# A two-layer hybrid denoising step: latent attention's up-projections as split-operand products, filter and spectrum steps among the first modulation rows, late output blocks rounded one block sooner

## What was changed

Latent attention's weights come as eleven tiles per layer of the common stream (four and two for the queries, four for the keys, one for the values), and are split like all others; `depth` gives how many blocks of 128 rows a tile has. The normalised inputs are split as well: ScalarE writes `kv_hi` and `q_hi` in step `mb`, VectorE `kv_lo` and `q_lo` in the new step `clo`, and step `cc` does both for the cached tokens. The four products run as three passes each. Steps `mb` change places, a path product stands between `cc` and `mv`, and some ScalarE copies of the query are merged.

In the first layer filter and spectrum steps (`filt`, `fdft`) stand among and behind the modulation rows (`pmrow`, `pmod`), ahead of the transposes `ht`. The filter tables are loaded ahead of all modulation weights, the spectrum tables ahead of the last three, and `x` behind them.

At the end of a layer the tiles of `woa` are rounded one block sooner, and a few VectorE steps behind them change places.

```diff
         p = [("pmod", g) for g in range(4)]
         f = [("ffn", 0), ("ffn", 1)] + [("filt", t) for t in range(NT)] + [("fdft", i) for i in range(5)]
         rows = [("pmrow", g) for g in range(4)]
-        s = [("lam", 0)] + f[:1] + rows[:1] + f[1:2] + rows[1:2] + p[:1] + rows[2:3] + p[1:2] + f[2:4] + rows[3:] + p[2:3]
-        s += f[4:5] + p[3:] + start_steps([], {2: f[5:6], 4: f[6:7]})
-        s += [("conv", 0), ("conv", 1), ("fdft", 0), ("fdft", 1), ("conv", 2), ("fdft", 2), ("conv", 3), ("fdft", 3), ("fdft", 4)]
+        s = [("lam", 0)] + f[:3] + rows[:2] + p[:1] + f[3:4] + p[1:2] + rows[2:3] + f[4:5] + p[2:3] + rows[3:] + f[5:6] + p[3:] + f[6:10]
+        s += start_steps([], {})
+        s += [("conv", c) for c in range(CT)] + f[10:]
     else:
         f = [("filt", t) for t in range(NT)]
...
     s += [("dasq", 3), ("dqkv", 0), ("dams", 3), ("dqkv", 1), ("dart", 0), ("dqkv", 2)] + [("dab", h) for h in range(DAH)]
     s += [("dqkv", 3), ("mms", 0), ("dqkv", 4), ("kr", 0), ("mms", 1)]
     p = path_steps(1)
-    s += p[:1] + [("mrt", 0)] + p[1:3] + [("mb", 0), ("mb", 1)] + p[3:] + [("cc", 0), ("sc", 0)]
+    s += p[:1] + [("mrt", 0)] + p[1:2] + [("mb", 1), ("mb", 0)] + p[2:3] + [("clo", 1), ("cc", 0)] + p[3:] + [("clo", 0), ("sc", 0)]
     s += [("mv", i) for i in range(3)]
 
...
         s += [gate] + mods.loads() + [branch] + mods.take(MOD_MERGE[l][d])
     last = l == DEPTH - 1
     between = [[], [("xt", 0)], [("xt", 1)], [("xt", 2)], [("xt", 3)], [("xta", 4)], [("xta", 5)], [("xta", 6)],
-               [("xta", 7), ("lna", 0)], [("xtb", 4), ("lnx", 0)], [("xtb", 5), ("lnx", 1)], [("xtb", 6), ("lnx", 2)]]
+               [("xta", 7), ("lna", 0)], [("xtb", 4), ("lnx", 0)], [("xtb", 5), ("lnx", 1)], [("xtb", 6)]]
     if not last:
         between[7].append(("nhigh", 0))
         between[8] = [("xta", 7), ("nhigh", 1), ("lna", 0)]
         between[9] += [("nlam", 0), ("nexp", 0)]
-        between[10] += [("nlow", 1), ("nexp", 1)]
+        between[10] += [("nexp", 1)]
     for n, (step, behind) in enumerate(zip([("wo", d) for d in range(4)] + [(half, d) for half in ("woa", "wob") for d in range(4, KD)], between)):
         s += [step] + behind + mods.take(MOD_OUT[l][n])
         if not last:
             s += {3: [("nffn", 0)], 4: [("nsin", 0)], 6: [("nffn", 1)], 7: [("nsin", 1)]}.get(n, [])
-    return s + [("xtb", 7), ("lnb", 0)] + [("lnb", 1), ("lnx", 3), ("lnx", 4)]
+    return s + [("xtb", 7), ("lnb", 0), ("lnx", 2), ("lnb", 1), ("lnx", 3), ("lnx", 4)] + [("nlow", 1)] * (not last)
 
 
...
     if kind == "mbranch":
         return [("br", i)]
+    if kind in ("mqn", "mqr"):
+        return [("uq", i + 4 * (kind == "mqr"))]
+    if kind == "mk" or (kind == "mv" and i == 0):
+        return [("u" + kind[1], i)]
     return [("out", i)] if kind in ("wo", "woa") else []
...
 NSPLIT = len(SPLIT)
 SPLIT_AT = {step: n for n, step in enumerate(SPLIT)}
+
+
+def depth(kind):
+
+    return {"mbranch": CT, "mqn": 3, "mqr": 3, "mk": 2}.get(kind, KD)
 
...
     "dab": lambda h: [("da_n", h + 1)],
     "dqkv": lambda i: [("c_raw", i + 1)],
     "kr": lambda i: [("kr_raw", 1)],
-    "cc": lambda i: [("cc_ready", 2)],
+    "cc": lambda i: [("c_lo", 2)],
+    "clo": lambda i: [],
     "mms": lambda i: [("m_ms", i + 1)],
-    "mb": lambda i: [("c_ready", i + 1)],
+    "mb": lambda i: [("c_ready", 2 - i)],
     "sc": lambda i: [("sc_ready", 1)],
     "mv": lambda i: [("mv_ready", i + 1)],
...
         for n, (a, b) in list(enumerate(zip(places, places[1:])))[1:]:
             near = b - a <= 2 or (SPLIT[n][0] == "conv" and b - a <= 3) or SPLIT[n] == ("qk", 0)
-            table[l, steps[a if near else a + 1][0]] = n + 2
+            if n + 2 < NSPLIT and SPLIT[n + 2][0] == "woa":
+                table[l, steps[places[n - 1] + 1][0]] = n + 2
+            else:
+                table[l, steps[a if near else a + 1][0]] = n + 2
         table[l, STEPS[l].index(("inv", 4))] = SPLIT_AT["qk", 2] + 1
         early = SPLIT_AT["conv", 8]
...
         ckv = area(work, 4480, 2, NKEY)
         Vm = area(work, 6016, 6, 512)
         mkT = area(work, 9088, 2, NKEY)
-        wukv = area(work, 10624, 2, 1024)
-        mq_lat = [area(work, off, LAT) for off in (12672, 12672 + NTOK, 11136)]
-        mq_ctx = [area(work, off, CTX) for off in (12672 + LAT, 12672 + NTOK + LAT, 20480)]
-        rq, rq_ctx = area(work, 12160, LAT), area(work, 18048, CTX)
+        mq = [area(work, off, NTOK) for off in (12672, 12672 + NTOK, 10624)]
+        mq_lat, mq_ctx = [q[:, 0:LAT] for q in mq], [q[:, LAT:NTOK] for q in mq]
+        rq_all = area(work, 11264, NTOK)
+        rq, rq_ctx = rq_all[:, 0:LAT], rq_all[:, LAT:NTOK]
+        kv_hi = [sb(f"kv_hi{k}", [128, NKEY], f32r, over=work_at + 4 * off) for k, off in enumerate((11904, 18048))]
+        kv_lo = sb("kv_lo", [128, 2, NKEY], f32r, over=work_at + 4 * 4480)
+        q_hi = sb("q_hi", [128, 3, NTOK], f32r, over=work_at + 4 * 18816)
+        q_lo = sb("q_lo", [128, 3, NTOK], f32r, over=work_at + 4 * 2560)
         Em = [area(work, 13952, NTOK), area(work, 13952 + NTOK, NTOK), raw[:, 0, 0:NTOK]]
         PTm = area(work, 15232, NT, LAT)
         PTmc = area(work, 17792, 2, 128)
-        wuq = area(work, 18176, 3, 768)
         sqm = area(work, 0, 3, NTOK)
         stc = area(work, 1920, KVL + MR)
+        new_kv = area(work, 2240, 2, CTX)
         msm = area(work, 12672, HALF)
         cc = area(work, 17216, KVL)
...
 
 
-        N_CONSTS, N_SMALL, N_FILTER, N_DA, N_ML = 2, 2, 2, 3, 4
+        N_CONSTS, N_SMALL, N_FILTER, N_DA, N_ML = 2, 2, 2, 3, 2
 
         @block.sync
...
                 if g >= NW:
                     lb, sb_, ib, (kb, _) = STREAM[g - NW]
                     sp.wait_ge(*after("w_lo", lb, SPLIT_AT[sb_, ib] + 1))
-                src = A[{"in": "w_in", "br": "w_branch", "out": "w_out"}[kind]][l, n]
+                src = A[{"in": "w_in", "br": "w_branch", "out": "w_out", "uq": "mla_uq", "uk": "mla_uk", "uv": "mla_uv"}[kind]][l, n]
                 sp.dma_start(W[:, g % NW, 0:src.shape[1], :], src).then_inc(w_here[g % NW], 16)
 
...
                 sp.dma_start(lnb, A["ln_b"][l].partition_broadcast(128)).then_inc(ln_here, 16)
 
             layer_tables(0, 0)
-            for g in range(2):
+            layer_tables(0, 1)
+            for g in range(NP):
                 first_modulation(g)
-            layer_tables(0, 1)
-            for g in range(2, NP):
+            layer_tables(0, 2)
+            for g in range(NP, KD):
                 first_modulation(g)
             load_x(0)
-            for g in range(NP, KD):
-                first_modulation(g)
             weight(0)
             weight(1)
-            layer_tables(0, 2)
             sp.wait_ge(c_rows, 1)
             sp.dma_start(c_silus, crow).then_inc(c_saved, 16)
...
                     if (kind, i) == ("dqkv", 3):
                         sp.wait_ge(*filled(l, "dams", 3))
                         sp.wait_ge(store_k, 48 * (l + 1))
-                        for dst, src in ((wuq, A["mla_w_uq"][l].rearrange("(k p) n -> p k n", p=128)),
-                                         (wukv, A["mla_w_ukv"][l].rearrange("(k p) n -> p k n", p=128)),
-                                         (cc, A["cache_mla_ckv"][0, l]), (ckr, A["cache_mla_krope"][0, l])):
+                        for dst, src in ((cc, A["cache_mla_ckv"][0, l]), (ckr, A["cache_mla_krope"][0, l])):
                             sp.dma_start(dst, src).then_inc(ml_here, 16)
                     if (kind, i) == ("mbranch", KD + 2):
...
                     elif kind == "sc":
                         pe.wait_ge(*freed(l, kind, i))
                         ps = slot(l, kind, i)
-                        pe.wait_ge(*after("c_ready", l, 2))
+                        pe.wait_ge(*after("c_hi", l, 2))
                         for c in range(2):
-                            transpose(ps[:, 128 * c:128 * c + 128], ckv[:, c, LKEY:NKEY])
+                            transpose(ps[:, 128 * c:128 * c + 128], new_kv[:, c])
                         transpose(ps[:, 512:512 + MR], krs[:, LAT:NTOK], MR).then_inc(full_of(l, kind, i), 1)
                     elif kind == "mv":
+                        n = SPLIT_AT["mv", 0]
                         if i == 0:
-                            pe.wait_ge(*after("cc_ready", l, 2))
+                            pe.wait_ge(*after("c_lo", l, 2))
+                            pe.wait_ge(*after("w_hi", l, n + 1))
+                            pe.wait_ge(*after("w_lo", l, n + 1))
                         pe.wait_ge(*freed(l, kind, i))
                         ps = slot(l, kind, i)
+                        wide_h, wide_l = [w[:, n % 2].rearrange("p (k a) n -> p k (a n)", k=2) for w in (Wh, Wl)]
                         for b in range(2):
-                            t = 2 * i + b
+                            t, out = slice(256 * i + 128 * b, 256 * i + 128 * b + 128), ps[:, 512 * b:512 * b + 512]
                             for k in range(2):
```

(106 more changed lines are left out.)

## The program it belongs to

```python
mod = (jax.nn.silu(c) @ w_mod[l] + b_mod[l])[:, None, :]      # shift, scale, gate
h = x * (1 + scale) + shift
proj = h @ p['w_in'][l]                                       # inputs of the branches, paths, merge
filt = hyena_filters(n, ...)                                  # two sine layers, w3, times exp(-t * exp(log_decay))
y_hy = hyena(hy_in, conv_w, conv_b, filt, skip)               # convolutions through a Fourier transform
c_q = rms_norm(mla_dq, p['mla_q_norm'][l])                    # 384 wide
qm = (c_q @ p['mla_w_uq'][l]).reshape(b, n, MLA_HEADS, MLA_NOPE + MLA_ROPE)     # 8 heads, 64 + 32
c_kv = rms_norm(mla_dkv, p['mla_kv_norm'][l])                 # 256 wide
ckv_all = jnp.concatenate([ctx_ckv, c_kv], axis=1)            # 128 cached tokens ahead
kv = (ckv_all @ p['mla_w_ukv'][l]).reshape(b, -1, MLA_HEADS, MLA_NOPE + MLA_V)  # 8 heads, 64 + 64
y_mla = mla_attention(q_nope, q_rope, kv[..., :MLA_NOPE], kr_all, kv[..., MLA_NOPE:])
br = jnp.stack([y_hy, y_da, y_mla], axis=2) * jax.nn.silu(paths.reshape(b, n, N_BRANCH, BR_W))
merged = jnp.sum(jax.nn.sigmoid(merge) * jnp.einsum('blni,nid->blnd', br, p['w_branch'][l]), axis=2)
x = layer_norm(ALPHA * x + gate * (merged @ p['w_out'][l]), p['ln_g'][l], p['ln_b'][l])
```

## The kernel as it stood

| | us |
|---|---|
| median of three runs | 1925.38 (1922.63 to 1925.43) |
| profiled execution, its own time | 1925.0 |
| its span in the trace | 1923.2 |
| TensorE matmul busy | 1802.9 (94%) |
| VectorE busy | 1125.5 (59%) |
| ScalarE busy | 670.4 (35%) |
| GpSimd busy | 451.7 (23%) |

### Profiler output for the unedited kernel

One profiled execution on the slowest core, in us unless ns is written; L12 is line 12 of the kernel. 1 busy time (PEld: TensorE's weight loads), 2 busy tenths in 40 slices (PEclk: granted clock), 3 DMA queues, 4 the chain that ended last, 5 costly groups with the idle time before them and its releaser, 6 DMA issues.

```text
span 1923.2 us, 27833 instructions
## 1 busy us (share of the span) xinstructions
PE 1802.9 (94%) x11336; PEld 1572.3 (82%) x11336; DVE 1125.5 (59%) x1606; ACT 670.4 (35%) x1159; POOL 451.7 (23%) x208
## 2 busy tenths in 40 slices
PE   4999999999999999999989999999999999999997
PEld 3788799877786777899876969997879677779996
DVE  4689894445343444377877989925434343434755
ACT  3434312434234444321263342234433344442222
POOL 0100033222231111367300001322122211115561
PEclk8999999999999999999999999999999999999999
DMA  8111122211210111353621112221122011014431
GB/s 347 44 55 34 33 89 71 60 40 51 105 50 26 34 34 39 114 198 115 245 88 33 56 33 78 77 61 46 38 72 99 22 37 33 30 48 142 164 111 66
DMA packets 48622, 150.01 MB, mean 78 GB/s; under 512 B 9386, under 2 KB 11050, under 8 KB 47728
## 3 DMA queue, kind: packets, MB, share of 16 engines
q1 hardware_dynamic: 44896, 134.09, 20.3%
q10 hardware_dynamic: 3600, 14.16, 2.2%
HBM read 141.63 MB, written 6.59 MB: 77 GB/s over the span
## 4 chain that ended last, share of the span: by engine, by line
PE 66%; DVE 23%; issue 4%; ACT 4%; DMA 2%; POOL 1%; SPq 0%; ACTq 0%; DVEq 0%; POOLq 0%
PE PS L817 15%; PE PS L818 14%; PE PS L822 14%; PE PS L889 4%; PE PS L878 3%; PE PS L1140 2%; PE PS L923 2%; PE PS L920 2%; PE PS L1073 2%; PE PS L902 2%; DVE MG L1779 1%; DVE Wl L1546 1%; DVE st L1525 1%; DMA pmod_w<-in_w_mod 1%; PE PS L1129 1%
## 5 line engine op out<-in xcount | busy, mean ns | idle before, releaser
L1958 POOL TENSOR_TENSOR Wl<-W,Wh 128x1024 fp32r<-128x1024 f32 (+1 forms) x156 | 350.3, 2247 | 1291.9 <-ACT Wh L1193 1234.7
L817 PE MATMUL PS<-Hh,Wh 128*128 128x320 f32 x2048 | 613.5, 314 | 20.8 <-ACT Wh L1193 12.3
L818 PE MATMUL PS<-Hl,Wh 128*128 128x320 f32 x2048 | 604.9, 310 | 0.0
L817 PEld LDWEIGHTS PS<-Hh,Wh 128*128 128x128 f32 x2048 | 386.7, 189 | 45.9 <-issue 29.0
L818 PEld LDWEIGHTS PS<-Hl,Wh 128*128 128x128 f32 x2048 | 386.8, 189 | 0.6 <-issue 0.5
L822 PE MATMUL PS<-Hh,Wl 128*128 128x320 f32 x2048 | 321.4, 309 | 0.9 <-POOL Wl L1958 0.9
L822 PEld LDWEIGHTS PS<-Hh,Wl 128*128 128x128 f32 x2048 | 305.5, 188 | 1.5 <-POOL Wl L1958 1.5
L1525 DVE TENSOR_REDUCE st<-PS 128x1 f32<-128x640 f32 (+1 forms) x160 | 114.8, 718 | 315.1 <-PE PS L902 172.7
L1193 ACT ACTIVATE work<-PS 128x640 f32<-128x640 f32 (+9 forms) x298 | 172.6, 592 | 250.6 <-PE PS L822 64.2
L1193 ACT ACTIVATE Wh<-W 128x1024 fp32r<-128x1024 f32 (+1 forms) x188 | 176.4, 943 | 62.0 <-PE PS L822 26.8
L1350 ACT ACTIVATE th<-PS 128x640 f32<-128x640 f32 x64 | 45.1, 705 | 366.0 <-PE PS L822 366.0
(11 more groups left out here) (234 smaller groups left out, 2502.8 us busy)
## 6 DMA issues: line engine op xcount, KB each, us to landing
W<-in_w_in SPq DMA_DIRECT2D x132, 512.0 KB, 3.5
W<-in_w_branch SPq DMA_DIRECT2D x48, 256.0 KB, 2.6
work<-in_w_mod_rows ACTq DMA_DIRECT2D x23, 512.0 KB, 3.7
pmod_w<-in_w_mod SPq DMA_DIRECT2D x8, 1024.0 KB, 14.4
W<-in_w_out SPq DMA_DIRECT2D x16, 512.0 KB, 4.5
work<-in_x_sample SPq DMA_DIRECT2D x2, 2048.0 KB
late_modulation_w<-in_w_mod_rows SPq DMA_DIRECT2D x5, 512.0 KB, 6.6
x_mid<-work SPq DMA_DIRECT2D x1, 2560.0 KB, 8.5
```

The lines of the kernel that those rows point to most:

```text
L817: pe.matmul(out, Wh[:, b, kk, :], xh[:, kk, t], start=kk == 0, stop=False)
L818: pe.matmul(out, Wh[:, b, kk, :], xl[:, kk, t], start=False, stop=False)
L1958: return pool.tensor_tensor(out, in_, high.bitcast(f32), ALU.subtract)
```

## On the chip

Run time went up by 0.52%.

| | before | after |
|---|---|---|
| median of five runs, us | 1925.28 | 1934.91 |
| lowest to highest | 1922.63 to 1925.43 | 1932.97 to 1936.2 |
| span of the trace | 1923.2 | 1932.2 |
| TensorE busy | 1802.9 | 1795.1 |

The changed kernel is slower: ratio 1.0052, 95% interval 1.0041 to 1.0063. TensorE has 7.8 us less to do, yet the span is 9.0 us longer.

The account below looks back on a forecast made before the run. The prediction took TensorE, busy 94% of the span, to bound the kernel nearly everywhere except the start. Products -18, splitting +3, start -11 and late output blocks -3 summed to -29 us: 1896 us, range 1882 to 1913.

Parts of the forecast that it names:

- the term for splitting: Eleven more tiles per layer for ScalarE and GpSimd to split make TensorE wait: 3 us taken off the gain.
- The forecast's own rival: New tiles share two split buffers: 44 waits of about 0.8 us, nothing won at the start; 1932 us, slower 0.05.
- The products themselves: Latent attention's weight products, split into three passes instead of f32: 10 us from query, 4 key, 4 value, together 18.
- The saving of a query tile: Latent attention's query products: 3.51 us in f32 becomes 2.65 us split, 0.86 us less; 12 tiles in both layers, 10 us.
- The start: Filters and three of five spectrum steps fill TensorE's holes early on, last modulation weights load ahead of X: 11 us less.
- the lower clock in view (0.82): At the start, some of the work moved was expected to run at a lower clock, 0.82.
- The late output blocks: TensorE waits 4.7 us for their rounding, four times; rounding one block sooner should give back about 3 us.

## Afterwards

### Why the prediction was wrong

The forecast was 1896 us, in a range of 1882 to 1913, with 0.9 on faster. The kernel took 1934.91 us, 9.6 us more than before (ratio 1.0052, 1.0041 to 1.0063).

**Main cause.** The value products of latent attention, which in f32 needed no preparation of their weights, became products of a split tile, and the remainder of that tile was placed in GpSimd's queue behind the remainder of the last path product. That remainder can't begin until the path product has ended and ScalarE and VectorE have worked on it. TensorE therefore stood for 8.1 us in each layer, and the granted clock then was 0.52 for 6.5 us. With the value tile's split moved one step sooner, one line of the placing rule and nothing else, the kernel took 1916.04 us instead of 1934.91, and that wait was gone: GpSimd had been idle 5.83 us at that place and did the tile there. The lower clock has its part in that: from the first to the last of the value products' leading passes (the first of the three passes of each product) it took 10.6 us in the first layer and 10.2 in the second, and 7.8 in both with the tile sooner, 5.2 us in all.

**The step that failed** is the term for splitting. The forecast counted eleven more tiles per layer, saw that TensorE waited 12.3 us in 14 places for split tiles, and took 3 us off. That is an average over places. At the value tile no product stands between the step that releases GpSimd and the product that wants the tile, and no other wait for a tile of GpSimd's is longer than 1.6 us; this tile alone cost 16.2 us of waiting and 5.2 us of clock, where 3 us had been allowed for all. The forecast's own rival, 44 waits of 0.8 us at the new tiles and nothing won at the start because the input lands later, gave 1932 us. It came near the measured 1934.91 by luck: it had the right resource and the wrong form. The waits for ScalarE's tiles grew from 12.3 to 18.6 us (1.9 of it one wait at the start), those for GpSimd's other tiles from 0.9 to 4.2, and the two for its value tile were 16.2; and no wait of TensorE's for the later input `x` shows at the start.

**The products themselves** were near the mark. From the value products to the output blocks the two layers are 14.0 us shorter once the wait is gone; 15 had been forecast, 18 less 3. The saving of a query tile was over-sized: 3.51 us, 12 records of six products, is its time at some places of the chain, but two in a row take 6.49 us, 3.25 each (chain of the kernel before: start us, us, query products):

```profile
584.90 6.49 PE PS L1140 x24
```

Split, two in a row take 2.65 us each, as forecast, so the saving there is 0.6 us rather than 0.86. What was not forecast at all is that the normalised inputs have to be split too, ahead of the value products. There ScalarE and VectorE get new work beside the last two path products, and TensorE's waits for split tiles just ahead of the value products go from 1.5 to 4.5 us in the first layer and from 2.6 to 5.6 in the second. With the tile sooner and the old start, the stretch from a layer's first projection to its value products is 2.2 and 1.4 us longer than before. That the new work causes this is read from the order of the instructions; no run takes it away. So the split products with the tile sooner and the old start took 1915.42 us, some 9 us less than the kernel before (ratio 0.9954) and not the 15 of the products or the 18 with the output blocks.

**The start** was forecast at 11 us and gave 0.6 by the traces. With the whole start put back the kernel took 1931.6 us (ratio 1.0036, 1.0023 to 1.0049), 3.3 us less than with the new one, though the intervals overlap. That holes could be filled was right: TensorE was busy 19.68 us of the first 37 instead of 14.07. But three spectrum steps also went ahead of the first projection. They ran for 6.71 us at a granted clock of 0.55, at twice the time per record that they have at full clock, and their VectorE arithmetic, 4.8 us, stood ahead of the modulated input in VectorE's queue. The first projection began at 59.9 us instead of 51.8. With these three steps put back behind the projections it began at 50.9 and the kernel took 1927.19 us, 7.7 us less, and 4.4 us less than with the whole start put back: so much the rest of the new start seems to be worth. The forecast counted the moved work as time saved and did not ask what stood behind it in VectorE's queue; it had the lower clock in view (0.82) and priced it too low.

**The late output blocks** were forecast at 3 us and gave nothing. Four waits of 4.7 us in total became one of 3.0 us (only the last tile still waits), and a wait of 1.9 us appeared where a transpose meets VectorE's arithmetic for the next layer's filter network. All of these lie in the first layer; in the second, TensorE waited for none of these tiles before either. The stretch from the first late tile to the next layer's first projection took 48.0 us before and 47.3 after. No run has the output blocks alone; together with the new start on the kernel before they changed nothing (1924.17 us, ratio 0.9999).

With both faults taken away, value tile sooner and spectrum steps behind, the kernel took 1910.89 us, ratio 0.9921 (0.9903 to 0.9939). That lies inside the forecast's range, but it is 14 to 15 us less than the kernel before where 29 were forecast: the change held about half of that gain, and two places in the order of work gave it back.

Left open: why the gain of the tile placed sooner, 18.9 us, is 2.5 us short of the 21.4 us that wait and clock add up to. Between the first projection and the value products of the second layer the trace with the tile sooner took 528.2 us and that of the full change 527.2 without its wait, with nearly the same order of work, so part of it may lie in the scatter of single traces.

### What to carry to other kernels

When an operand that was ready becomes one that another engine must prepare, look at the first product that uses it and at what stands ahead of the preparation in that engine's queue; an average over all the tiles that are prepared so says nothing about it. A tile's split belongs ahead of the epilogue of the product before, if its buffer is free by then, since the engine is idle while that product runs. And work moved into a hole brings its followers along: what it puts on the next engine's queue may stand ahead of the path that ends the hole.

### What the runs showed of the hardware

The low clock outlasts the pause that causes it. After 8.2 us with next to no product the granted clock was 0.52 over the next 6.5 us, although TensorE was busy for 6.48 of them; a wait of 8.1 us thus cost 2.8 us more in the first layer and 2.4 in the second (first to last leading pass of the value products 10.6 and 10.2 us instead of 7.8).

GpSimd and VectorE slow each other when both subtract. GpSimd's subtraction of 128x640 took 1.58 us at 559.48, with VectorE on an instruction that reads PSUM for one of its inputs, and 2.17 to 2.22 us while VectorE wrote `kv_lo` or `q_lo`; of 128x384 it took 1.01 us by itself and 1.60 beside them. VectorE's own subtraction of 128x640 took 0.82 us at 59.05, ahead of any GpSimd work, and the three of `q_lo` 5.78 us together. They aren't slowed alike: in both layers they took 0.83, 2.16 and 2.96 us. The first starts just ahead of GpSimd's `BRl` (580.17 and 580.21) and has its usual time; the second ends at 583.1, 0.7 us behind the end of `BRl` (582.38), and the third at 585.95, 0.7 us behind the end of `Wl` (585.27). That is what it looks like if the two engines take turns by whole instructions. As an estimate from these times, about 1.1 of the 8.1 us of waiting came from this (0.6 on `BRl`, 2.17 instead of 1.58; 0.5 on `Wl`, 2.92 instead of the 2.43 at 561.01). The Trainium skill, SBUF — State Buffer, section SBUF: two separate sides, tells of a port pair that one instruction holds to its end, and for which a VectorE instruction with two SBUF inputs and a GpSimd instruction that reads SBUF contend. That such pairs get longer here agrees with it, as do the turns by whole instructions with the lock that it describes.
